# A streaming encoder layer on eight cores: halo tile fetched later, up projection by token blocks, attention values moved between two pieces

### What is the reference?

```python
mod = silu(c) @ w_ada + b_ada -> sh1, sc1, gt1, sh2, sc2, gt2
h = rmsnorm(x) * (1 + sc1) + sh1
q, k, v, glu_in, gate_in = h @ w_in
A = attention(q, k, v)      # window: own chunk of 64 and the 128 before; bias, sinks
B = swish(layernorm(depthwise_conv31(glu(glu_in)))) @ w_conv_out
m = (sigmoid(g_a) * (A @ w_attn_out) + sigmoid(g_b) * B) @ w_out
x = x + gt1 * m
h2 = rmsnorm(x) * (1 + sc2) + sh2
gate, up = h2 @ w_ffn_up
x = x + gt2 * ((silu(gate) * up) @ w_ffn_down)
y = rmsnorm_final(x)
```

### Which lines change?

The x tiles of s = 0 are fetched in the order 1, 2, 3, 0, 4 to 9, and SyncE issues the last seven once `ada2` has landed. Tile 0 is normalised after tiles 1 to 3 and transposed behind the first four query blocks. Projections and down use five PSUM banks in turn and the transposes of the first norm three (before: six and two). VectorE's four constant operations stand before the values of tiles 4 to 7. In attention the values follow the first half of a step's pieces. In the output stage each tile is finished one turn sooner on ScalarE and VectorE, four up blocks stand before the transposes of tile 8 (two before those of tile 7), and the first two up groups go by token blocks.

```diff
--- before.py
+++ after.py
@@ -339,9 +339,9 @@
         x = lambda *ts: [("x", t, 0) for t in ts]
         n = lambda *ts: [("n", t, 0) for t in ts]
         if s == 0:
-            order = x(0, 1, 2, 3) + n(0, 1, 2, 3)
-            order += q(0, 0) + x(4) + q(1, 0) + x(5) + n(4) + k(0) + x(6) + n(5) + v(0, 1) + x(7) + n(6) + v(2, 3) + n(7)
-            order += q(0, 1) + x(8) + q(1, 1) + x(9) + n(8) + k(1) + n(9) + v(4, 5, 6, 7)
+            order = x(1, 2, 3) + n(1, 2, 3) + x(0)
+            order += q(0, 0) + n(0) + x(4) + q(1, 0) + x(5) + n(4) + k(0) + x(6) + n(5) + v(0, 1) + x(7) + n(6) + v(2, 3) + n(7)
+            order += q(0, 1) + x(8) + q(1, 1) + x(9) + n(8) + k(1) + n(9) + [("constants", 0, 0)] + v(4, 5, 6, 7)
             order += q(0, 2) + q(1, 2) + k(2) + v(8, 9)
         else:
             order = [i for h in range(2) for bi in range(3) for i in q(h, bi)] + [i for bi in range(3) for i in k(bi)] + v(*range(NT))
@@ -375,8 +375,8 @@
 
     def up_order(self):
 
-        order = [(0, fc, bi) for bi in range(3) for fc in range(2)]
-        return order + [(gi, fc, bi) for gi in range(1, 11) for fc in range(2) for bi in range(3)]
+        order = [(gi, fc, bi) for gi, bi in ((0, 0), (0, 1), (1, 0), (0, 2), (1, 1), (1, 2)) for fc in range(2)]
+        return order + [(gi, fc, bi) for gi in range(2, 11) for fc in range(2) for bi in range(3)]
 
     def down_order(self):
 
@@ -455,7 +455,7 @@
         done = self.sig("pe_norm1")
         pe.wait_ge(self.sig("d_identb"), 0)
         pe.wait_ge(self.sig("dve_norm1"), ("xn", s, t))
-        ps = self.claim(self.ring(6, 2), ("xt", s, t), self.sig(other(t) + "_norm1")).bitcast(BF16)
+        ps = self.claim(self.ring(5, 3), ("xt", s, t), self.sig(other(t) + "_norm1")).bitcast(BF16)
         xn = self.normalised(s, t)
         for c in range(8):
             m = nc.tensor.transpose(out=ps[:, c * 128:(c + 1) * 128], in_=xn[:, c * 128:(c + 1) * 128], identity=self.identb[:, :])
@@ -465,22 +465,21 @@
         nc, pe = self.nc, self.pe
         done = self.sig("pe_proj")
 
-        def tiles(hi):
-
-            pe.wait_ge(self.sig("act_norm1"), ("xt", s, (hi - 1) // 2 * 2))
-            if hi >= 2:
-                pe.wait_ge(self.sig("dve_norm1"), ("xt", s, hi // 2 * 2 - 1))
+        def tiles(lo, hi):
+
+            for t in range(lo, hi):
+                pe.wait_ge(self.sig(other(t) + "_norm1"), ("xt", s, t))
 
         def wide(key, v, c0, n0, n1, freed_by):
-            tiles(n1 // 128)
-            ps = self.claim(self.ring(0, 6), key, freed_by)
+            tiles(n0 // 128, n1 // 128)
+            ps = self.claim(self.ring(0, 5), key, freed_by)
             for kc in range(8):
                 m = nc.tensor.matmul(ps[:, 0:n1 - n0], lhsT=v[:, kc, c0:c0 + 128], rhs=self.hT[:, kc, n0:n1], start=(kc == 0), stop=(kc == 7))
             m.then_inc(done.sem, done.count(key))
 
         def tokens(key, v, c0, t, freed_by):
-            tiles(t + 1)
-            ps = self.claim(self.ring(0, 6), key, freed_by)
+            tiles(t, t + 1)
+            ps = self.claim(self.ring(0, 5), key, freed_by)
             for kc in range(8):
                 m = nc.tensor.matmul(ps[:, 0:256], lhsT=self.hT[:, kc, 128 * t:128 * t + 128], rhs=v[:, kc, c0:c0 + 256],
                                      start=(kc == 0), stop=(kc == 7))
@@ -490,7 +489,7 @@
             key = (kind, s, i, bi)
             if kind == "n":
                 self.pe_norm1_tile(s, i)
-            elif kind == "x":
+            elif kind in ("x", "constants"):
                 pass
             elif kind == "q":
                 wide(key, self.weight(s, f"q{i // 4}"), (i % 4) * 128, *NB_Q[bi], self.sig(other(i + bi) + "_proj"))
@@ -589,10 +588,10 @@
         for n in range(ns + 3):
             if n < ns:
                 scores(n)
+            for piece in pieces[2 * n]:
+                self.pe_piece(s, *piece)
             if n >= 3:
                 values(n - 3)
-            for piece in pieces[2 * n]:
-                self.pe_piece(s, *piece)
             if 2 <= n < ns + 2:
                 transposes(n - 2)
             for piece in pieces[2 * n + 1]:
@@ -720,13 +719,15 @@
                     self.slot_used(s, f"wo{gi}", done, key)
             if t >= 2:
                 transposes(t - 2)
-        for turn in range(2):
-            self.pe_up_block(s, turn, 5)
+        self.pe_up_block(s, 0, 5)
+        self.pe_up_block(s, 1, 5)
         transposes(7)
+        self.pe_up_block(s, 2, 5)
+        self.pe_up_block(s, 3, 5)
         transposes(8)
 
     def pe_ffn_up(self, s):
-        for turn in range(2, 66):
+        for turn in range(4, 66):
             self.pe_up_block(s, turn, 8)
             if s == 0 and self.up_order()[turn] in ((5, 1, 2), (6, 1, 2)):
                 self.pe_row(1, self.up_order()[turn][0] - 5, self.ring(0, 8))
@@ -759,7 +760,7 @@
             v = self.weight(s, name, 11)
             pe.wait_ge(self.sig("dve_up"), ("up", s, 65 if kh == 1 else 32))
             if kh == 0:
-                bank[t] = self.claim(self.ring(0, 6), key, self.sig("dve_down"))
+                bank[t] = self.claim(self.ring(0, 5), key, self.sig("dve_down"))
             for kc in range(11):
                 m = nc.tensor.matmul(bank[t][:, :], lhsT=self.actT[:, 11 * kh + kc, 128 * t:128 * t + 128], rhs=v[:, kc, :],
                                      start=(kh == 0 and kc == 0), stop=(kh == 1 and kc == 10))
@@ -1009,18 +1010,19 @@
                 self.act_scale_shift(self.bank(("ht", s, t)).bitcast(BF16), t, 8, s, 2, 3, done, ("ht", s, t))
 
         for t in range(9):
-            if t >= 3:
-                finish(t - 3)
+            if t >= 2:
+                finish(t - 2)
             act.wait_ge(self.sig("pool_out"), ("x1", s, 1, t))
             self.act_square(self.X1[:, t, :], self.sqb2, self.stat_slot(2, s, t), done, (s, t))
-        finish(6)
         self.act_up_block(s, 0)
         self.act_up_block(s, 1)
         finish(7)
+        self.act_up_block(s, 2)
+        self.act_up_block(s, 3)
         finish(8)
 
     def act_ffn_up(self, s):
-        for turn in range(2, 66):
+        for turn in range(4, 66):
             self.act_up_block(s, turn)
 
     def act_up_block(self, s, turn):
@@ -1196,6 +1198,8 @@
                     for q in range(2):
                         for gi in range(2):
                             self.dve_mod(q, gi)
+            elif kind == "constants":
+                self.dve_constants()
             elif kind == "n":
                 self.dve_norm1_finish(s, i)
             elif kind == "q" and other(i + bi) == "dve":
@@ -1219,8 +1223,6 @@
             elif kind == "kn":
                 dve.wait_ge(mm, key)
                 staged(key, self.bank(key)[:, 0:256])
-        if s == 0:
-            self.dve_constants()
         dve.wait_ge(mm, ("kc", s, 1))
         if s == 1:
             for n in range(2):
@@ -1453,15 +1453,16 @@
                 turn += 1
             if t >= 1:
                 normalise(t - 1)
-        finish(6)
+            if t >= 2:
+                finish(t - 2)
         normalise(8)
-        self.dve_up_block(s, 0)
-        self.dve_up_block(s, 1)
         finish(7)
+        for turn in range(4):
+            self.dve_up_block(s, turn)
         finish(8)
 
     def dve_ffn_up(self, s):
-        for turn in range(2, 66):
+        for turn in range(4, 66):
             self.dve_up_block(s, turn)
             if s == 0 and self.up_order()[turn] in ((5, 1, 2), (6, 1, 2)):
                 self.dve_row(1, self.up_order()[turn][0] - 5)
@@ -1719,9 +1720,11 @@
             sp.wait_ge(self.sig("pe_out"), ("ht", 0, 8))
             sp.wait_ge(self.sig("pool_out"), ("x1", 0, 1, 8))
             sp.wait_ge(self.sig("act_out"), ("sq", 0, 8))
-        for t in range(NT):
+        for n, t in enumerate([1, 2, 3, 0, 4, 5, 6, 7, 8, 9] if s == 0 else range(NT)):
             rows = self.xp[1024 * s:1024 * s + 128, :] if t == 0 else self.token_rows(s, t - 1)
             if s == 0:
+                if n == 3:
+                    sp.wait_ge(self.sig("w_landed2"), self.w_index[(0, "ada2")])
                 self.fetch(self.xs0[t], rows, f"x_landed{t}", (s, t))
                 continue
             if t >= 3:
```

### What did one profiled run look like?

One profiled execution on the slowest core, in us unless ns is written; L12 is line 12 of the kernel. 1 busy time (PEld: TensorE's weight loads), 2 busy tenths in 40 slices (PEclk: granted clock), 3 DMA queues, 4 the chain that ended last, 5 costly groups with the idle time before them and its releaser, 6 DMA issues.

```text
span 1407.1 us, 28184 instructions; the slowest of 8 cores (1396.5 to 1407.1 us)
## 1 busy us (share of the span) xinstructions
PE 1302.6 (93%) x10000; PEld 745.7 (53%) x10000; DVE 590.4 (42%) x1610; ACT 534.0 (38%) x1430; POOL 322.3 (23%) x435
## 2 busy tenths in 40 slices
PE   1699999999999799999999999998999989999997
PEld 1365555555654466565445655555655446666443
DVE  0345666466225422222464466654832542222115
ACT  2444666544213511113352266664521451111012
POOL 1103444320235200000221144441023520000122
PEclk9999999999999899999999999999999999999999
DMA  9906544568661334584347345346443154334323
GB/s 175 225 7 138 109 84 93 105 177 151 110 127 31 60 64 82 94 192 108 92 135 160 77 105 105 78 87 206 83 78 66 31 105 76 60 61 86 68 44 133
DMA packets 36262, 143.11 MB, mean 102 GB/s; under 512 B 7385, under 2 KB 9433, under 8 KB 26389
## 3 DMA queue, kind: packets, MB, share of 16 engines
q0 software_dynamic: 12432, 83.65, 33.8%
q1 hardware_dynamic: 23693, 57.67, 14.3%
HBM read 193.56 MB, written 11.40 MB: 146 GB/s over the span
## 4 chain that ended last, share of the span: by engine, by line
PE 79%; ACT 6%; DMA 5%; DVE 5%; issue 4%; POOL 1%; SPq 0%; DVEq 0%; POOLq 0%; ACTq 0%
PE psum_all L746 24%; PE psum_all L693 16%; PE psum_all L764 11%; PE psum_all L611 7%; PE psum_all L478 6%; PE psum_all L630 5%; DMA arena<-xp 3%; DMA wsl<-wg 2%; PE psum_all L717 2%; ACT arena L893 2%; PE psum_all L560 2%; DVE hT L1151 2%; PE psum_all L577 1%; PE psum_all L546 1%; ACT arena L804 1%
## 5 line engine op out<-in xcount | busy, mean ns | idle before, releaser
L746 PE MATMUL psum_all<-hT,wsl 128*128 128x384 bf16 x2112 | 348.4, 328 | 8.9 <-DVE hT L1151 6.1
L746 PEld LDWEIGHTS psum_all<-hT,wsl 128*128 128x128 bf16 x2112 | 207.6, 98 | 148.7 <-issue 14.5
L1477 DVE TENSOR_TENSOR arena<-psum_all,arena 128x384 bf16<-128x384 f32 x132 | 73.4, 557 | 271.4 <-PE psum_all L746 261.6
L764 PE MATMUL psum_all<-wsl,arena 128*128 128x512 bf16 x792 | 172.9, 379 | 0.0
L1033 ACT ACTIVATE arena<-psum_all 128x384 bf16<-128x384 f32 x132 | 64.7, 492 | 270.4 <-PE psum_all L746 270.3
L1597 POOL TENSOR_TENSOR arena<-arena 128x384 bf16<-128x384 f32 (+2 forms) x152 | 125.3, 846 | 161.9 <-DVE arena L1265 161.9
L893 ACT ACTIVATE arena<-arena 128x193 f32<-128x193 f32 x288 | 127.6, 445 | 85.6 <-DVE arena L1258 85.4
L298 POOL DMA_DIRECT2D wsl<-wg x68 | 38.0, 560 | 517.2 <-PE psum_all L746 251.4
L693 PE MATMUL psum_all<-hT,wsl 128*128 128x384 bf16 x768 | 141.0, 327 | 4.7 <-DMA wsl<-wg 3.0
L611 PE MATMUL psum_all<-hT,wsl 128*128 128x416 bf16 (+2 forms) x768 | 144.6, 334 | 0.0
L693 PE MATMUL psum_all<-arena,wsl 128*128 128x384 bf16 x768 | 141.8, 327 | 0.0
(11 more groups left out here) (119 smaller groups left out, 1371.0 us busy)
## 6 DMA issues: line engine op xcount, KB each, us to landing
wsl<-wg POOLq DMA_DIRECT2D x68, 1024.0 KB, 10.0
arena<-xp SPq DMA_DIRECT2D x34, 512.0 KB, 10.5
wsl<-wd POOLq DMA_DIRECT2D x8, 1408.0 KB, 10.4
yp<-arena SPq DMA_DIRECT2D x16, 512.0 KB, 2.6
arena<-arena SPq DMA_DIRECT2D x64, 78.2 KB, 2.4
arena<-arena SPq DMA_DIRECT2D x64, 78.2 KB, 2.4
arena<-arena SPq DMA_DIRECT2D x64, 78.1 KB, 2.4
arena<-arena SPq DMA_DIRECT2D x64, 78.1 KB, 2.4
```

Of the source, the lines that this page charges most:

```text
L746: m = nc.tensor.matmul(ps[:, 0:384], lhsT=v[:, kc, c0:c0 + 128], rhs=self.hT[:, kc, n0:n1], start=(kc == 0), stop=(kc == 7))
L764: m = nc.tensor.matmul(bank[t][:, :], lhsT=self.actT[:, 11 * kh + kc, 128 * t:128 * t + 128], rhs=v[:, kc, :], start=(kh == 0 and kc == 0) ...
L1477: i = nc.vector.tensor_tensor(out=self.actT[:, 2 * gi + fc, n0:n1], in0=self.bank(key)[:, 0:384], in1=self.sgs[turn % 2], op=ALU.mult)
```

### How fast was the old version?

| | |
|---|---|
| time, median of 3 runs | 1406.53 us (1405.75 to 1407.34) |
| profiled execution, its own time | 1408.63 us |
| its span, slowest core (core 1) | 1407.1 us |
| spans of the 8 cores | 1396.5 to 1407.1 us |
| PE busy over the span | 1302.6 us (93%) |
| DVE, ACT, POOL busy | 590.4, 534.0, 322.3 us |
| DMA share, 20 to 37, 37 to 53 and 53 to 78 us | 1.02, 1.02, 0.67 |
| PE busy in 150 to 350 and 700 to 900 us | 188.01 and 192.06 us of 200 |
| granted TensorE clock, 110 to 115, 115 to 120, 120 to 125 us | 0.84, 0.50, 0.98 |
| DMA of one weight group, issue to landing, median | 10.0 us |

### Faster or slower?

Faster: a run takes 2.2% less time than it did.

| | before | after |
|---|---|---|
| time, median | 1406.53 us | 1376.02 us (1374.64 to 1376.88) |
| ratio of after to before | | 0.978, 95% interval 0.9761 to 0.9799 |
| profiled execution, its own time | 1408.63 us | 1374.64 us |
| its span, slowest core | 1407.1 us (core 1) | 1373.1 us (core 3) |
| PE busy over the span | 1302.6 us (93%) | 1299.7 us (95%) |

A forecast was written before the change was run, and what follows sets the result against it. TensorE is busy for 93% of the span, so only its waits can be won: start 8, attention 6, second norm 5 and 2, together 21 us, less 3 us for overlap, gives 1388.5 us, between 1380 and 1399 us.

The forecast's parts named there:

- Start: Up to the first scores: queries start 7 us sooner, about 4.5 us stay, constants 1.5 us, clock 2 us; sum 8 us.
- The clock behind the start: Behind the idle stretch at 111 to 114 us: with it shortened, the clock of 0.50 may not come; 2 us.
- Attention: Attention stages: pieces now hide the evictions that values wait for, 7.1 and 4.0 us of near 17 us; counted 6 us.
- the discount: In attention: the transposes lose the cover of the pieces, so only 6 us counted of waits near 17 us.
- Second norm: Second norm to up: two more up blocks fill waits of 6.07 and 2.86 us; 5 us in s = 0, 2 us in s = 1.
- Taking off 3 us because such gains overlap: Whole kernel: gains overlap and some come back as later waits, so 3 us are taken off the 21 us.
- The other way that the prediction named: Attention: later values delay ScalarE's output copy and convolution evictions, 36 steps at 0.6 us, start gives nothing; about 1411 us; slower 0.04.

### Why was the prediction right in direction and too small?

The main cause of the 30.5 us is the place of the attention values. Before, they stood right behind the scores, and PE (TensorE) waited there for ScalarE's copy of the last output out of PSUM bank 3 or for VectorE's eviction of the transposes, that is for its copy of them out of PSUM. Moved behind the first half of a step's pieces (matmul groups of the convolution that wait for neither), they find both done. With this edit alone the kernel took 1392.6 us, 14.4 us less than before; with everything but this edit it took 1391.6 us, 15.6 us more than the whole change. With the edit in every second step only, those that claim bank 3 anew, it brought 11.2 us, and exactly the waits of those steps went.

- **Start, forecast 8 us with its clock: about right.** The steps were that the last tile that the first queries need comes at 33.6 us (it did: 33.9), that their weights land and the queries start at 45.5 us (landed at 45.72 us on core 3; median start of the cores 45.5), that the load of the keys' weights (`kv`) then holds the keys to about 62 us (it landed at 61.10 us, they started at 61.45 us), and that 6 us are left at the first scores (7 us on the profiled cores, 113.98 to 106.97 us; 6.3 us by the median core). One reading was off without consequence: DMA was full until about 70 us and not 77 (share 0.96 in 53 to 70 us, 0.05 in 70 to 78 us). With the start alone the kernel was 8.5 us faster; some 3 us of that stand in shorter up stages, which that edit reaches only through the bank rings (which PSUM banks a stage uses in turn), so the start itself brought 5 to 6 us. Its own parts, the order of the tiles, their later issue and the place of the constants, were not run one by one.
- **The clock behind the start: half right.** The forecast was that the stretch at the low level behind 114 us goes. All eight cores had one before, and four of eight after. Core 1 before had 0.50 in 115 to 120 us; the slowest core after still had 0.86 and 0.80 in 105 to 110 and 110 to 115 us. Low stretches went elsewhere, though, above all at up (below): the mean granted clock of the slowest core rose from 0.987 to 0.993. By these means its loss fell from 1.3% of 1407 us to 0.7% of 1373 us, that is from 18 to 10 us of clock time, an upper bound as it counts idle time and the tail.
- **Attention, forecast 6 us: the mechanism was right and the size wrong.** The step that failed was the discount: of waits near 17 us I counted 6, because the transposes would lose the cover that the pieces had given them. They lost nothing. They wait for GpSimd's normalised weights of two steps before and for VectorE to have evicted the last transposes, and the values beside them wait for that same eviction; no wait of the transposes is in the list after. The two stages lost 8.4 and 6.4 us, 14.8 together, against 16.7 us of listed waits.
- **Second norm, forecast 5 us in s = 0 and 2 us in s = 1: 7.6 and 2.4 us on the stages. The cause of the wait was wrong, and the clock was left out.** I took the wait of 6.07 us before the third up block for time that more up blocks would fill. It was a bank: that block reads tiles 3 to 5, but its two banks, 6 and 7, were those of the transposed tiles 7 and 8, and PE stood until VectorE, itself behind two up blocks, had evicted tile 7. With the new order alone the same clash moved to the fifth block (3.0 us behind ScalarE's 4.84 us eviction of tile 8) and the kernel was only 3.2 us faster. With the new order and the new rings, and the start as before, it was 10.7 us faster. That part of the diff, which looked like bookkeeping of the start, is worth 7.5 us there. That the fifth block then waits for `up1`, about 10 us behind its issue, was right: 1.56 and 2.53 us. In time without work the change won 4.8 us in s = 0 and 0.6 us in s = 1 (14.7 us from the first to the third block before, 15.3 us to the fifth after, with 5.4 us more of work; 11.5 and 16.2 us in s = 1). The clock, which the forecast put at nothing here, gave the most of the rest: before, PE worked for 4.20 and 4.28 us of the stretches at 0.50 around the third blocks; at the full level that work takes half as long, so by this estimate 2.1 us went with each stretch. The order of the blocks and the tiles finished one turn sooner were not run one by one.
- **Taking off 3 us because such gains overlap: wrong.** The three parts alone bring 14.4, 8.5 and 3.2 us, 26.1 together, and the whole 30.5. They add to more than their sum because the second norm's part needs the rings that came with the start's part. With the 10.7 us that it brings with the rings, and 5 to 6 us for the start without the up stages, the sum is 30 to 31 us.

The other way that the prediction named, values that hold back ScalarE's output copy and with it the evictions behind it, did not come: in the kernel with the values alone ScalarE's output copy holds PE only for 0.3 us at the end of each attention stage. Its figure of 1411 us cannot be followed: 36 steps are one attention stage and not both, and 36 times 0.6 us are 21.6 us on top of 1406.5 us, from which the prediction does not say what it takes off.

The Trainium skill, Perfetto Trace Analysis, section Optimizing Tensor Performance, wants independent matmul groups to rotate through different PSUM banks so that the eviction of one overlaps the matmuls of the next. The traces agree (in down, whose groups rotate, PE is idle for 0.0 us before all 792 matmuls), and show that a rotation alone is not enough: the ring of all eight banks that up uses and the ring of the last three that the transposes use met in a bank that was still to be evicted, and PE waited 6.07 us.

### What carries over to other kernels?

When an in-order engine waits in front of a short group, look at what stands behind that group and needs nothing: exchange the two before discounting, and count the listed waits in full unless a trace names a new one. When the releaser of a wait is an eviction of data that the waiting block does not read, it is a buffer clash, so write down which bank each side holds; the phase of a rotation is set by every stage that shares it, and an edit far ahead can make or break it. Where the rows show a stretch at the lower clock around a wait, price it with the wait: half of the time that PE worked in it. Where a resource is full from the start, as DMA here, an order that brings the first consumer forward gains only up to the next load in line, and that can be read off beforehand.

### What did the runs show of the hardware?

- TensorE's granted clock fell to its lower level around short waits: in the kernel before, 0.50 in 115 to 120 us after the wait at 111.8 to 114.0 us, and 0.67 in 470 to 485 us around waits of 2.21 and 6.07 us. After the change the second is gone: 1.00 in 455 to 470 us, with waits of 1.58 and 1.56 us. The first is not, though its wait is now 0.94 us: 0.86 in 105 to 110 us and 0.80 in 110 to 115 us on core 3, and 1.00 in 100 to 120 us on core 7 with the same wait. The Trainium skill, TensorE: Matmul & The Clock Gate, section Part 1, says that the throttled state is the default and activity releases it; the rows agree: in the kernel before PE was busy for all of 115 to 120 us, and the granted clock is 0.98 in 120 to 125 us.

The stretches at the second norm, first of core 1 before, then of core 3 after:

```profile
470.00:485.00 15.00, 6.72 (x41) 3.65 (x40) 4.45 (x13) 11.62 (x31) 2.67 (x3) 0.67 0.75 139
```

```profile
455.00:470.00 15.00, 11.52 (x75) 6.70 (x74) 6.09 (x16) 9.19 (x25) 0.00 (x0) 1.00 0.80 141
```

- Which waits bring the clock down differs between cores that run the same program: after the change core 7 has a mean granted clock of 0.998 and a span of 1363.7 us, core 3 0.993 and 1373.1 us. The 0.5% between their clocks are up to 7 of the 9.4 us between their spans (an estimate from the means), so a good part of the spread between cores, and of the metric, which is the slowest one, is the clock.
- The first queries ran slowly although the granted clock of 0 to 50 us is printed as 1.00: after the change 32 matmuls of 384 columns took 7.47 us from 46.28 us on, and the next 32 took 5.36 us. It was the lower level. They start 0.32 us apart up to 50.4 us and 0.16 us apart from 50.7 us on, and the clock records of this core begin only at 50.6 us, so that the 1.00 before it is not measured. On core 1 of the same execution the granted clock of 45.7 to 52.5 us is 0.50.
